# Mixture of experts: the later weight loads wait for the third token list instead of the first gather

## The edit

SyncE's wait ahead of the last seven weight loads of the opening is replaced: instead of the landing of the first gather it waits for VectorE's step `idx2`, the third token list. The loads, their order and their sizes stay as they are, and so do the gathers. The same code runs in both layers.

```diff
@@ -1257,7 +1257,7 @@
                 load_down(0)
                 load_gu(1, 0)
 
-                sp.wait_ge(xe_in[0], 16)
+                sp.wait_ge(vector.done, vector.at("idx2"))
                 load_gu(1, 1)
                 load_down(1)
                 sp.wait_ge(tensor.done, tensor.at("logitsT"))
```

## The computation

```python
def hier_moe(x, w_group, b_group, w_router, b_router, w_gate, w_up, w_down):
    t = x.reshape(bsz * s, d)
    g_prob = jax.nn.softmax((t @ w_group).astype(F32) + b_group.astype(F32), axis=-1)
    g_w, g_idx = lax.top_k(g_prob, 1)
    e_logits = ((t @ w_router).astype(F32) + b_router.astype(F32)).reshape(n_tok, N_EXPERT_GROUPS, EXPERTS_PER_GROUP)
    ...
    e_w, e_idx = lax.top_k(jax.nn.softmax(e_logits, axis=-1), TOP_K_IN_GROUP)
    ...
    hid = jax.nn.silu(jnp.einsum('td,edf->tef', t, w_gate)) * jnp.einsum('td,edf->tef', t, w_up)
    hid = hid * combine[:, :, None].astype(hid.dtype)
    return jnp.einsum('tef,efd->td', hid, w_down).reshape(bsz, s, d)

for l in range(DEPTH):
    ...
    h2 = rms_norm(x, norm_ffn_g[l])
    x = x + hier_moe(h2, ...)
```

## Baseline

| | |
|---|---|
| median of 3 runs | 1139.44 us (1137.85 to 1143.63) |
| the profiled execution: its own time | 1140.09 us |
| its span in the profile | 1138.3 us |
| TensorE (PE) busy | 973.6 us, 86% of the span |
| VectorE (DVE) busy | 646.6 us, 57% |
| ScalarE (ACT) busy | 528.3 us, 46% |
| GpSimd (POOL) busy | 247.9 us, 22% |
| mean granted TensorE clock | 0.943 of full speed |
| moved by DMA | 210.52 MB, mean 185 GB/s |

### Its profile

How to read it: one execution, slowest core, us unless ns; L and a number is a source line. 1 busy time by engine, 2 the same in 40 slices (tenths; PEclk the granted TensorE clock), 3 DMA queues, 4 the chain that set the end, 5 groups by cost and what they waited for, 6 DMA issues and landing times. The chain is left out here.

```text
span 1138.3 us, 12007 instructions
## 1 busy us (share of the span) xinstructions
PE 973.6 (86%) x4272; PEld 677.1 (59%) x4273; DVE 646.6 (57%) x934; ACT 528.3 (46%) x894; POOL 247.9 (22%) x188
## 2 busy tenths in 40 slices
PE   2998999998895799999189999999979859999950
PEld 2887676554564577666078776664546537667730
DVE  5795345444334677776359823455362356777735
ACT  5456443635313455654364363445451145566513
POOL 1553323204100111100244431430230011111011
PEclk9999999999997899999689999999999879999985
DMA  5536102200305999993562811211030199999825
GB/s 180 192 105 231 72 20 74 111 1 1 130 1 226 386 395 414 417 418 148 185 228 75 288 51 50 75 37 75 1 130 0 65 370 393 396 415 420 326 97 199
DMA packets 50782, 210.52 MB, mean 185 GB/s; under 512 B 4256, under 2 KB 18848, under 8 KB 34336
## 3 DMA queue, kind: packets, MB, share of 16 engines
q1 hardware_dynamic: 43808, 184.55, 41.8%
q0 software_dynamic: 6912, 25.17, 6.0%
HBM read 171.95 MB, written 37.75 MB: 184 GB/s over the span
## 5 line engine op out<-in xcount | busy, mean ns | idle before, releaser
L1544 DVE TENSOR_TENSOR gu_lo<-w_gu,gu_hi 128x2048 fp32r<-128x2048 f32 x64 | 146.5, 2291 | 87.7 <-ACT gu_hi L1406 87.7
L1126 POOL TENSOR_TENSOR w_lo<-ring,w_hi 128x512 fp32r<-128x512 f32 x104 | 140.7, 1365 | 241.2 <-ACT w_hi L698 240.8
L436 PE MATMUL bank<-hT_hi,w_hi 128*128 128x512 f32 x416 | 171.3, 412 | 5.1 <-issue 1.9
L436 PE MATMUL bank<-hT_hi,w_lo 128*128 128x512 f32 x416 | 162.4, 390 | 0.0
L436 PE MATMUL bank<-hT_lo,w_hi 128*128 128x512 f32 x416 | 162.1, 390 | 0.0
L1406 ACT ACTIVATE gu_hi<-w_gu 128x2048 fp32r<-128x2048 f32 x64 | 122.5, 1914 | 81.4 <-PE bank L1303 75.4
L1303 PE MATMUL bank<-w_down,hidT 128*128 128x512 f32 x256 | 115.4, 593 | 1.5 <-ACT hidT L1431 1.5
L1303 PE MATMUL bank<-gu_hi,xT_hi 128*128 128x512 f32 x256 | 105.3, 411 | 6.4 <-DVE xT_lo L1549 6.4
L1303 PE MATMUL bank<-gu_hi,xT_lo 128*128 128x512 f32 x256 | 101.9, 398 | 0.0
L1303 PE MATMUL bank<-gu_lo,xT_hi 128*128 128x512 f32 x256 | 101.9, 398 | 0.0
L1294 POOL DMA_INDIRECT xe<-h,idx x32 | 40.0, 1252 | 282.6 <-DVE ye L1611 204.4
(11 more groups left out here) (252 smaller groups left out, 1597.2 us busy)
## 6 DMA issues: line engine op xcount, KB each, us to landing
w_gu<-in_w_moe SPq DMA_DIRECT2D x64, 1024.0 KB, 11.4
w_down<-in_w_moe SPq DMA_DIRECT2D x32, 1024.0 KB, 7.7
ring<-in_w_in SPq DMA_DIRECT2D x24, 1024.0 KB, 4.8
y<-ye SPq DMA_DIRECT2D x32, 512.0 KB, 6.1
y<-zeros SPq DMA_DIRECT2D x2, 5120.0 KB, 20.5
residual<-arena SPq DMA_DIRECT2D x2, 2048.0 KB, 11.8
ring<-in_w_out SPq DMA_DIRECT2D x4, 1024.0 KB, 4.8
arena<-residual SPq DMA_DIRECT2D x2, 2048.0 KB, 7.9
```

Of the source, the lines that this page charges most:

```text
L436: return pe.matmul(out, lhsT, rhs, start=start, stop=stop, skip_group_check=True)
L1126: pool.tensor_tensor(w_lo[:, n % 2, HALF[part], :], ring[:, slot % 2, HALF[part], at:at + P], w_hi[:, n % 2, HALF[part], :].bitcast(F32), ...
L1544: tt(w_lo[:, part, :], w_gu[:, e % GU_AHEAD, part, :], w_hi[:, part, :].bitcast(F32), ALU.subtract).then_inc(vector.done, vector.step(f"w_ ...
```

## A guess before measuring

TensorE was taken as the bound: idle until the first gather lands, then setting the pace with the DMA engines full too. 1139.4 us plus 4 us in each of two layers gave 1147.4, predicted as 1147 us, range 1138.5 to 1151.

## Timing with the edit

The edit cost 0.64% of the run time.

| | before | after |
|---|---|---|
| median | 1142.4 us (1137.85 to 1144.34, 15 runs) | 1147.67 us (1144.29 to 1153.68, 15 runs) |
| ratio, 95% interval | | 1.0064 (1.0051 to 1.0078) |
| the profiled execution: its own time | 1140.09 us | 1151.65 us |
| its span | 1138.3 us | 1149.9 us |
| TensorE busy | 973.6 us | 974.6 us |

The kernel is slower by 0.64% by the ratio, which is 7.3 us of 1142; the medians are 5.3 us apart and the means of the 15 runs 6.6 us. The work is the same.

What follows compares the result with a forecast made beforehand.

Steps and rivals of the forecast that it cites:

- the time would rise by about 8 us: Whole kernel: 4 us more in each of two layers, from 1139.4 to 1147.4 us; slower by over 0.5% had chance 0.67.
- the sum: Whole kernel: 1139.4 us before plus 4 us of later first transpose in each of two layers, 1147.4 us.
- The term of the sum: First gather of each layer: landing like a median one, 10.1 instead of 5.3 us, 4.8 us later, taken as 4 us.
- the delay would pass to the end of the stage almost whole: After the first transpose: TensorE sets the pace, busy 25.00 of 25 us, so its delay passes on and earlier weights shorten nothing.
- The step that failed: First gather: its half-microsecond head start puts some rows under way before the weights, so 4 us instead of 4.8 per layer.
- The way to the other side: Expert stage held by 414 GB/s: filling the lull brings 845 KB forward, 2.0 us per layer, 1135.4 us; no separate chance.
- The rival in which the gather keeps its place ahead of the weights: First gather: nothing moves and the time stays at 1139.4 us; a result within 0.5% had chance 0.27.

## Review

### Why the prediction was right, and one reason in it was not

The main cause of the slowdown: the first gather of each layer's expert part shares the DMA engines with weights that nobody needs yet, and lands later. TensorE, which has nothing else to do, waits 9.30 instead of 5.13 us for it in the first layer and 8.39 instead of 4.74 us in the second, 7.8 us in both, and the kernel takes 7.3 us more by the ratio (1.0064, 1.0051 to 1.0078).

- That the time would rise by about 8 us, to 1147 us: it was 1147.67 us. That the two meet within a microsecond is luck in part: the kernel before measured 1142.4 us in the 15 runs beside it, not the 1139.4 us that the sum started from, so by medians the rise is 5.3 us; by the ratio it is 7.3 us.
- The term of the sum, a first gather landing about 4 us later in each layer: TensorE's wait for it grew by 4.17 and 3.65 us. (The 5.13 us of the trace before are counted from TensorE's last own work at 368.02 us, not from the end of the third list at 368.22 us, as the prediction had it; the sum does not use this.) With the first transpose alone held back by about 4 us and every transfer left in its place, the kernel took 1149.98 us, ratio 1.0074: a late start of TensorE by itself, with no weight requested early, makes the whole effect. With seven requests of 1/32 of the bytes at the early point the ratio was 1.0009 (0.9997 to 1.0021): it takes the bytes.
- That the delay would pass to the end of the stage almost whole, as TensorE is without a gap in the steady stretch: from the first transpose to the last copy of the stage it was 171.24 us before and 172.48 us after in the first layer, 172.79 and 172.89 us in the second. The 1.24 us more in the first layer go with 3.4 us more at TensorE's lower clock level (11.2 instead of 7.7 us), which stages of the kernel without early weights have as well.
- The step that failed is the reason for taking 4 us and not 4.8 us, that some of the gather's rows would be under way before the weights, thanks to its head start of half a microsecond. None were when the requests left, nor for three to four microseconds after. The first packet of token rows moved 4.6 us after the gather's issue in the first layer and 3.7 us in the second, against 2.0 and 1.8 us before the change, after 1.56 and 1.27 MB from the weights' queue instead of 0.80 and 0.79 MB. By the sum of the two parts, a later first packet makes 2.6 of the 4.2 us in the first layer and 1.8 of the 3.7 us in the second, and a slower passage the rest. The size of 4 us held by luck: the price of a first gather among weights was itself lower than the median of 10.1 us that was taken for it, 9.5 and 8.7 us from issue to first transpose.
- The way to the other side, that 845 KB moved forward would save 2 us in each layer: the lull was filled as foreseen, 356 instead of 245 GB/s in 371 to 376 us, and the DMA engines went idle later instead, 289 instead of 395 GB/s in 400 to 425 us, with TensorE busy 25.00 of 25 us in both kernels. The kernel whose first transpose was held back shows the same later lull (308 GB/s) with no weight moved forward, so the lull belongs to the late TensorE.
- The rival in which the gather keeps its place ahead of the weights did not happen, and nor did its opposite: with no wait at all, and the weights requested up to 10 us before the gather, the waits were 8.74 and 8.13 us, not longer than with the change.

On how the two queues shared the time: in 374.5 to 377.5 us of the changed kernel they moved 93 and 94 packets, 0.76 MB of weights in packets of 8 KB, one to a row, and 0.37 MB of token rows in packets of 4 KB. With the weights requested in 28 parts whose rows have 2 KB, the gathers moved 0.74 MB in the same 3 us and the ratio fell to 1.0023 (1.0002 to 1.0044). In that kernel SyncE also took until 386 us to issue the requests, instead of 373 us, so the length of the rows is not the only difference. That the queues take turns packet by packet was the author's assumption for this run: the 93 and 94 packets agree with it, the 201 and 271 packets of the kernel with short rows are not an even split, and no run shows the turns themselves.

How the cost grows with the bytes is shown in part. With one early megabyte instead of seven the kernel took 1.0062 of the time before in 4 runs and 1.0038 in 12, with 3 to 4.5 us of longer waits in the profiles. In its first layer the gather's first packet was as late as with all seven (4.6 us after the issue), but the rows then took 2.1 us to TensorE's start instead of 4.9 us, and the wait was 1.4 us longer than before instead of 4.2 us. There the late start alone costs the smaller part, and the weights that move beside the rows during their passage cost the larger one.

What stays open: why the gather's first packet starts 2.6 us later. That goes with the bytes of the other queue (with the requests cut to 1/32 of their bytes, TensorE's wait was not longer), and it does not grow with everything that stands there: with at least nine requests of 1 MB not landed when the gather was issued it was 4.3 us after the issue. But no run shows where the bytes that go first, 1.2 to 1.8 MB, stand ahead of it. Open too is how much of the gain of the split requests comes from their shorter rows.

### What to carry to other kernels

Where an engine stands idle for one small transfer, bulk loads requested beside it can make it land later: here another engine issued them, the first 0.4 us after the gather, and the seven megabytes made the wait for the gather 4.2 us longer in the first layer and 3.7 us in the second. Hold such loads back until the small transfer has landed if they are not needed soon. A lull in the DMA engines beside such a wait need not be a gain to be had: filling it, 356 instead of 245 GB/s, bought nothing here, so ask first whether the stage behind it ever waits for the bytes. If both must run together, try the bulk transfer in smaller requests with shorter rows: here they left the gathers 0.74 instead of 0.37 MB in 3 us, at a ratio of 1.0023 instead of 1.0064. And where a change is worth a few microseconds of 1140, look at the granted clock of the stage before comparing single profiles: stages with more and with less of the lower level differed by up to 2.4 us here.

### What the runs showed of the hardware that was not expected

- With seven more megabytes requested from 0.4 us behind it on, the first gather's first packet moved 4.6 us after its issue, against 2.0 us before the change, and 1.56 MB of weights moved ahead of it, against 0.80 MB; in the second layer it was 3.7 against 1.8 us, and 1.27 against 0.79 MB.
- With nine requests of 1 MB not landed when the gather was issued, its first packet moved 4.3 us later, after 1.84 MB and not after all nine.
- While both queues moved in the changed kernel, their packets (here single rows) were nearly equal in number and not their bytes: 93 and 94 packets with 0.76 and 0.37 MB in 374.5 to 377.5 us, 103 and 102 packets with 0.71 and 0.41 MB in 934 to 937 us of the second layer. With weight rows of 2 KB they were 271 and 201 packets, 0.49 and 0.74 MB, in 374.5 to 377.5 us.
- TensorE's clock fell for a second time, from 1.00 to 0.50 for 3.4 us, in nine of the 16 stages of the profiled executions; those took 172.4 to 173.3 us from the first transpose to the last copy, the others 170.9 to 171.2 us.
- 28 requests of 256 KB in place of seven of 1 MB did not make the kernel slower than the seven: 1144.2 against 1147.67 us, each beside its own runs of before (1.0023 and 1.0064).
